# Weight buffers given back in halves, and layer 1's first tile scaled by a diagonal matrix in its transposes

### What does this kernel compute?

```python
def reference(x, ...):
    for layer in range(2):
        mix = nsa_mixer(x, ...) if layer % 2 == 0 else moba_mixer(x, w_in, w_out)
        x = layer_norm(alpha * x + mix, ln_g[layer, 0], ln_b[layer, 0])
        ffn = grouped_moe(x, router_w, router_bias, w_gate[layer], w_up[layer], w_down[layer])
        x = layer_norm(alpha * x + ffn, ln_g[layer, 1], ln_b[layer, 1])
def layer_norm(x, g, b):
    return (x - mean) * rsqrt(var + eps) * g + b
def moba_mixer(h, w_in, w_out):
    q, k, v = split(h @ w_in, 3) ...            # w_in: 1024 x 3072
def grouped_moe(...):                           # per expert e, 16 of them
    he = silu(xt @ w_gate[e]) * (xt @ w_up[e])  # 1024 x 512 each
    out += (he @ w_down[e]) * gate[:, e:e + 1]  # 512 x 1024
```

### What was edited?

Four things are altered; the rest of the code is as before.

1. Chunks 11 to 16 (`HALF_FREED`) are loaded in halves, in pairs: (11, 12), (13, 14), (15, 16). The first halves wait for a new increment of `gate_part`, which PE gives halfway through the block that uses the buffer (pair 0's up, pair 0's down, pair 1's gate), the second halves for its end. `gate_part` counts 6 for a layer instead of 3.
2. The last pair's down chunks are loaded in quarters (`load_last_down`), and `from_hidden` uses them quarter by quarter, each for both column halves: (k, w) = (0,0), (0,1), (1,0), ... where it was (0,0), (1,0), (0,1), (1,1), (2,0), ...
3. Layer 1's first tile is no longer shifted by DVE before its transposes. PE writes the shift `b`, transposed, into PSUM by eight fp32 products of the row of `b` in all partitions with one column of the identity; adds eight fp32 products of the scaled rows with `diag`, the identity times `rstd`, which POOL makes; and only then DVE shifts the rows themselves, late. Tile 0's transposes take banks 2 and 3, tile 1's 4 and 5. The `keep_warm` matmuls at this place go from 14 + 5 to 1.
4. In tile 0 of the first projection the products are ordered by kind: eight `xh * high`, eight `xl * high`, eight `xh * low`, with tile 1's transposes between the low ones. Low part 6 is made by DVE, the other seven by POOL.

```diff
+        HALF_FREED = range(SLOT + 3, SLOT + 9)
+        LASTDOWN = 6 * PAIRS - 2
+            def load_half_freed(n, freed):
+                for h in range(2):
+                    for what in (("moe", n), ("moe", n + 1)):
+                        if h == 0:
+                            sp.wait_ge(main.gate_part, FREED * l + freed)
+                        else:
+                            slot_free(what)
+                        c = slice(2 * D * h, 2 * D * (h + 1))
+                        sp.dma_start(in_slot(what)[:, c], ...[:, c]).then_inc(landing(what, h)[0], 16)
...
+            def load_last_down(l):
+                for q in range(4):
+                    for e in range(2):
+                        if q == 0:
+                            slot_free(what)
+                        c = slice(D * q, D * (q + 1))
+                        sp.dma_start(in_slot(what)[:, c], ...[:, c]).then_inc(last_quarter(l, e, q)[0], 16)
...
+            def first_tile_by_product():
+                for j in range(KJ):
+                    mm(to, xh[:, j, tok], FIRST_HI[1][j], start=(j == 0), stop=False)
+                for j in range(KJ):
+                    mm(to, xl[:, j, tok], FIRST_HI[1][j], start=False, stop=False)
+                for j in range(KJ):
+                    if j in (4, 6):
+                        transpose_half(1, j // 2 - 2)
+                    last = mm(to, xh[:, j, tok], first_lo_at(1, j), start=False, stop=(j == KJ - 1))
...
+            def shifts_of_first_tile():
+                pe.wait_ge(R.ln_in, rbase[0].ln_in + 32)
+                for j in range(KJ):
+                    mm(ps[:, xt_bank(1, 0) + j // 4, ...], lnw[:, 1, j * P:(j + 1) * P], ident[:, 0:1].to_broadcast([P, P]),
+                       start=(j % 4 == 0), stop=False, skip_group_check=True)
+            def scaled_first_tile():
+                pe.wait_ge(N.rstd, T + 1)
+                for j in range(KJ):
+                    last = mm(ps[:, xt_bank(1, 0) + j // 4, ...], X[:, 0, j * P:(j + 1) * P], diag[:, :],
+                              start=False, stop=True, skip_group_check=True)
...
-                    for e in range(2):
+                    for e in range(2 if i < PAIRS - 1 else 0):
                         pe.wait_ge(*landing(chunks[4 + e], 0))
...
-                keep_warm(4 if l == 0 else 1, (9, 14)[l])
-                transpose_x(l, 0)
-                keep_warm(4, (7, 5)[l])
+                    shifts_of_first_tile()
+                    scaled_first_tile()
+                    keep_warm(1, 1)
...
+                        if k == 1 and t == 0:
+                            step(last)
+                            last = tt(diag[:, :], ident, rstd[:, 0:1].to_broadcast([P, P]), ALU.mult)
...
-                layer_norm(1, 0, 4, R.ln_in, C.ln_in + 32)
+                ln_stats(1, 0)
+                dve.wait_ge(R.ln_in, C.ln_in + 32)
+                for w in range(2):
+                    ln_scale(0, w, 4).then_inc(N.x_ready, 1)
                 half_stats(1, 0, 6, main.comb, n + 2)
-                split_x(1, 0, (0,))
                 step(half_stats(1, 1, 6, main.comb, n + 4))
-                split_x(1, 0, (1,))
-                layer_norm(1, 1, 6, R.ln_in, C.ln_in + 32)
+                ln_stats(1, 1)
+                split_x(1, 0)
+                dve.wait_ge(N.rstd, T + 2)
+                for w in range(2):
+                    step(ln_scale(1, w, 6, ps[:, 6 + w, :]))
+                    ln_shift(1, w, ps[:, 6 + w, :]).then_inc(N.x_ready, 1)
+                dve.wait_ge(first_hi, KJ + BY_DVE + 1)
+                tt(first_lo_at(1, BY_DVE), to, FIRST_HI[1][BY_DVE], ALU.subtract).then_inc(first_lo_dve, 1)
                 split_x(1, 1)
+                for w in range(2):
+                    dve.wait_ge(L.xt, base[1].xt + w + 1)
+                    ln_shift(0, w)
```

More of the change, by code:

```diff
@@ L130, in build @@
         cmaskb = sb("cmaskb", [P, T, CS], BF16)
+        diag = sb("diag", [P, P])
         over = sb("over", [1, 2], I32)
@@ L849, in gather, with to_hidden @@
                 last.then_inc(rd.gathered, 1)
-            def to_hidden(to, xe, at, slots, done, parts=(), second=(), part_done=None):
+            def to_hidden(to, xe, at, slots, done, parts=(), second=(), part_done=None, part_at=()):
                 for j in range(KJ):
@@ L873, in transpose_hidden, with from_hidden @@
                 last.then_inc(rd.ht, 1)
-            def from_hidden(rd, slots, order, second=None):
-                for n, (k, w) in enumerate(order):
-                    if second and n == 4:
-                        for to in second:
-                            pe.wait_ge(*landing(to, 1))
+            def from_hidden(rd, slots, half_done=None, quarters=None):
+                for k, w in ((k, w) for k in range(FJ) for w in range(2)):
+                    if half_done and (k, w) == (2, 0):
+                        last.then_inc(half_done, 1)
+                    if quarters and w == 0:
+                        for e in range(2):
+                            pe.wait_ge(*quarters(e, k))
                     for e in range(2):
@@ L944, in experts @@
                     if i < PAIRS - 1:
-                        from_hidden(rd, slots[4:6], [(k, w) for k in range(FJ) for w in range(2)])
+                        from_hidden(rd, slots[4:6], rd.gate_part if i == 0 else None)
                     else:
-                        from_hidden(rd, slots[4:6], [(k, w) for h in range(2) for w in range(2) for k in (2 * h, 2 * h + 1)],
-                                    chunks[4:6])
+                        from_hidden(rd, slots[4:6], quarters=lambda e, q: last_quarter(l, e, q))
                     if more:
@@ L970, in spare_round @@
                     pe.wait_ge(rd.ht_sb, n1)
[L971 removed]
+                    from_hidden(rd, [ring[:, 4], ring[:, 5]])
                     combine(rd, 0, (pe.snap(2 * i + 2 * PAIRS * rho + 1), pe.snap(2 * i + 2 * PAIRS * rho + 2)))
@@ L1416, in _ @@
                 if l == 0:
-                    first_unit_lo(range(4, KJ))
+                    first_unit_lo((4, 5, 7))
                 else:
```

95 lines of the change are left out of this document (73 added, 22 removed).

### What does the profiler show before the change?

How to read it: one execution, slowest core, us unless ns; L and a number is a source line. 1 busy time by engine, 2 the same in 40 slices (tenths; PEclk the granted TensorE clock), 3 DMA queues, 4 the chain that set the end, 5 groups by cost and what they waited for, 6 DMA issues and landing times.

```text
span 745.8 us, 9008 instructions
## 1 busy us (share of the span) xinstructions
PE 722.0 (97%) x3693; PEld 388.7 (52%) x3693; DVE 282.9 (38%) x527; ACT 201.0 (27%) x459; POOL 111.1 (15%) x91
## 2 busy tenths in 40 slices
PE   8999999999999999999899999999999999999994
PEld 5877766774344344343347887656434434434331
DVE  4385675363222121122155785636322212112214
ACT  5343689232110110110033546513210011011101
POOL 0011378312000000000043221401200000000001
PEclk9999999999999999999999999999999999999997
DMA  9999800167999999999999964016799999999992
GB/s 329 311 382 422 366 1 1 58 245 299 356 430 431 427 427 427 428 427 420 421 388 387 413 230 185 30 57 239 301 362 431 431 423 432 423 430 425 421 420 107
DMA packets 42700, 245.06 MB, mean 329 GB/s; under 512 B 5920, under 2 KB 10144, under 8 KB 29344
## 3 DMA queue, kind: packets, MB, share of 16 engines
q1 hardware_dynamic: 42656, 244.43, 81.5%
HBM read 243.37 MB, written 1.05 MB: 328 GB/s over the span
## 4 chain that ended last, share of the span: by engine, by line
PE 81%; DMA 9%; DVE 5%; ACT 2%; POOL 1%; issue 1%; SPq 0%; DVEq 0%
PE ps L861 25%; PE ps L882 13%; DMA ring<-in_w_up 8%; PE ps L781 5%; PE ps L583 4%; PE ps L585 4%; PE ps L584 4%; PE ps L846 3%; PE ps L892 3%; PE ps L674 2%; PE ps L660 2%; PE ps L699 2%; PE ps L837 1%; DMA ring<-in_w_in 1%; ACT R L1166 1%
## 5 line engine op out<-in xcount | busy, mean ns | idle before, releaser
L861 PE MATMUL ps<-ring,R 128*64 128x512 f32 x928 | 227.1, 595 | 0.4 <-DMA ring<-in_w_up 0.4
L861 PEld LDWEIGHTS ps<-ring,R 128*64 128x64 f32 x928 | 70.6, 137 | 108.8 <-issue 107.2
L882 PE MATMUL ps<-ring,R 128*64 128x512 f32 x448 | 113.4, 595 | 0.6 <-issue 0.6
L1117 ACT ACTIVATE wh<-ps,small 128x512 fp32r<-128x512 f32 x32 | 22.0, 688 | 266.2 <-PE ps L882 264.6
L1453 DVE TENSOR_TENSOR wl_r<-ring,wh 128x512 fp32r<-128x512 f32 x72 | 55.7, 791 | 42.6 <-ACT wh L1095 42.2
L882 PEld LDWEIGHTS ps<-ring,R 128*64 128x64 f32 x448 | 35.0, 137 | 67.7 <-issue 65.2
L1679 DVE SCALAR_TENSOR_TENSOR wl_r<-ps,small,wh 128x512 fp32r<-128x512 f32 x32 | 24.0, 751 | 105.3 <-ACT wh L1117 104.6
L583 PE MATMUL ps<-wh,xh_r 128*128 128x512 f32 x144 | 57.7, 400 | 1.1 <-DVE wl_r L1453 1.0
L1095 ACT CAST wh<-ring 128x512 fp32r<-128x512 f32 x72 | 44.5, 624 | 49.2 <-PE ps L585 48.2
L1668 DVE TENSOR_TENSOR R<-R,ps 128x512 f32<-128x512 f32 x16 | 17.2, 1074 | 105.6 <-PE ps L861 105.6
L585 PE MATMUL ps<-wh,xl 128*128 128x512 f32 x144 | 56.2, 391 | 0.0
(11 more groups left out here) (223 smaller groups left out, 995.4 us busy)
## 6 DMA issues: line engine op xcount, KB each, us to landing
ring<-in_w_gate SPq DMA_DIRECT2D x28, 2048.0 KB, 18.4
ring<-in_w_up SPq DMA_DIRECT2D x22, 2048.0 KB, 18.6
ring<-in_w_down SPq DMA_DIRECT2D x22, 2048.0 KB, 20.8
ring<-in_w_in SPq DMA_DIRECT2D x21, 1024.0 KB, 14.2
ring<-in_w_out SPq DMA_DIRECT2D x8, 1024.0 KB, 14.7
R<-in_w_up SPq DMA_DIRECT2D x4, 2048.0 KB, 17.8
R<-in_w_down SPq DMA_DIRECT2D x4, 2048.0 KB, 20.1
ring<-in_w_gate SPq DMA_DIRECT2D x8, 1024.0 KB, 26.1
```

Source lines behind the costliest of these rows:

```text
L861: last = mm(ps[64 * e:64 * e + 64, to, :], xe[:, j, at + 64 * e:at + 64 * e + 64], slots[e][:, j * UNIT:(j + 1) * UNIT], start=(j == 0), s ...
L882: last = mm(ps[64 * e:64 * e + 64, 2 + w, :], hT[:, k, 64 * e:64 * e + 64], slots[e][:, at:at + UNIT], start=(k == 0), stop=(k == FJ - 1))
```

### What were the times without the change?

| | us |
|---|---|
| median of 3 runs | 746.95 (745.62 to 748.08) |
| the profiled execution | 747.59, its span 745.8 |
| PE busy | 722.0 (97% of the span) |
| DVE, ACT, POOL busy | 282.9, 201.0, 111.1 |
| bytes read | 243.37 MB, 328 GB/s over the span |

### Did it help?

New time over old: 0.9928, so faster.

| | before | changed |
|---|---|---|
| median on one chip (7 runs each) | 748.46 us (745.62 to 749.94) | 741.85 us (741.37 to 746.05) |
| ratio | | 0.9928, 95% interval 0.9904 to 0.9953 |
| profiled execution | 747.59, span 745.8 | 741.85, span 740.0 |

The forecast was 741.6 us, with a range of 739.0 to 745.4. The ratio is that of the means (748.2 and 742.9, 5.3 us apart; the medians are 6.6 apart). Applied to 746.95, from which the forecast was counted, it gives 741.6, and its interval 739.8 to 743.4. So the change is faster by 0.5 to 1.0%. That forecast and measurement agree to a tenth is luck, since the interval is 3.6 us wide.

What follows compares the result with a forecast made beforehand. The prediction took PE to bound the kernel nearly everywhere, with 3.54 us lost waiting for DMA and 1.5 us of waits between the layers. Its terms, -3.5 + 0.2 - 2.0 = -5.3 us from 746.95, gave 741.6 us, range 739.0 to 745.4.

Steps and rivals of the forecast that it cites:

- stream, layer 0: Layer 0's experts: chunks 11 to 16 in halves put the weight stream ahead, removing 2.26 us of PE's DMA waits.
- stream, layer 1: Layer 1's experts: the same halves remove PE's 1.28 us wait before the second half of pair 7's up block.
- boundary, with the order of the last down block: Between the layers: second unit starts 2.0 us earlier, less 0.1 us for layer 0's new last down order.
- order of the last down block, layer 1: Layer 1's end: column half 0 ends later, pushing `combine` of half 1 back by about 0.1 us.
- the four waits: PE's DMA waits in the last pairs: 0.41, 0.52 and 1.33 us in layer 0, 1.28 in layer 1.
- The hole: DMA after pair 0: 361 and 367 GB/s instead of 430, with nothing started between 180.25 and 187.26 us.
- the lead: Weight stream: ahead by 2.6 us in layer 0 and 2.3 in layer 1, against needs of 2.26 and 1.28.
- Rival C: Weight stream: the lead is lost again on the way, only the boundary gains, 745.2 us; chance 0.12.
- The cover that the quarters were to give: Last down block: if the stream is less far ahead, 1.8 us of PE work hangs on the last piece, not 3.5.
- the three marks: Between the layers: scaled products 2.0 us after last `combine` ends; first product 5.2, second unit 17.7 after half 1's `combine` starts.
- Rival B: Between the layers: late hand-overs leave the boundary only 0.3 us of gain, 743.4 us; chance 0.18.
- Rival D: Between the layers: the clock falls with eighteen filler matmuls less; chance 0.04 together with other slowings.

Runs made afterwards that it cites:

- e2: The changed kernel without the halved and quartered loads, so the boundary change alone on the old weight stream: 745.68 us, ratio 0.9968.
- e5: The kernel before without its 14 and 5 filler matmuls between the layers: span 743.8 us, boundary 28.63 us against 28.58 with filler.
- e1: The kernel before plus only the stream changes (chunks 11 to 16 in halves, last down in quarters), boundary code unchanged: 744.53 us, ratio 0.9951.
- e3: The changed kernel with the last pair's down chunks again in halves and in the old order: 743.13 us in one run.
- e9: The changed kernel, quarters kept, with the last down block's steps reordered so column half 0 is ready after six steps instead of seven: 741.62 us in one run.
- e7: The changed kernel with POOL making tile 1's `rstd` before low part 3 instead of behind it: 744.39 us, boundary 26.09 us.
- e8: The changed kernel with DVE making low part 6 before its wait for tile 1's `rstd`: boundary 26.10 us; no total time given.
- e11: The e6 kernel once more and timed, with tile 0's products by piece in the changed kernel: median 750.41 us over ten runs, ratio 1.0031.
- e4: The changed kernel with only chunks 11 and 12, of 11 to 16, loaded in halves: 743.76 us in one run.
- e12: The e11 kernel without alignment of PE's instructions ahead of each layer's last down block: four runs 741.61 to 744.40 us, six 748.39 to 750.48, ratio 0.9988.
- e6: The changed kernel with tile 0's products ordered by piece (high, low, rest for each j) instead of by kind: 749.69 us, boundary 27.50 us.

### Why was the prediction right?

By its own terms:

| term | predicted | measured |
|---|---|---|
| stream, layer 0 | -2.26 | -2.53 |
| stream, layer 1 | -1.28 | -1.39 |
| boundary, with the order of the last down block | -2.0 + 0.1 | -2.04 |
| order of the last down block, layer 1 | +0.1 | +0.09 |
| start, not part of the change | 0 | +0.10 |
| sum | -5.3 | -5.8 |

**The stream.** The step from waits to gain held: what PE had lost to DMA it got back. It got 0.38 us more than the four waits; the prediction had allowed up to 0.1 beside each. The hole, its cause in the queue and the new starts were right (chunk 11 at 183.93, predicted 183.7; 13 at 193.79, predicted 193.6; 15 at 201.95, predicted 201.8). No DMA wait is left, so the lead covers the need. But the size rested on one execution, and that was luck. The earlier trace rows are at the upper end of what the old stream loses: in layer 0 e2 lost 1.1 us less and e5 1.4 us less. The time of e1 over ten runs bears the size out all the same, 3.7 us below before, but only with an interval of 2.5 to 4.9. Rival C is refuted by e1. The new increments of `gate_part` are six in the kernel, not twelve; the 0.6 us that the prediction names as their bound is that of six.

**The last down chunks.** Their order costs what was predicted (0.12 to 0.13 at the boundary and 0.10 to 0.11 at the end, in e3 and e9), by the same mechanism: `combine` of half 1 starts 8.89 us after the start of the block instead of 8.66, and ends at 9.96 instead of 9.85. The cover that the quarters were to give was not needed.

**The boundary.** Two of the three marks came out nearly to the tenth: scaled products 1.95 us after the last `combine` ends (2.0 predicted), second unit 17.66 us after `combine` of half 1 starts (17.7). The first product came sooner, at 4.87 (5.2). Single steps were off and cancelled out, which is luck. The chain that the prediction read before the change had one link wrong: the transposes waited for the filler to end, not for the shift, as e1 and e5 show, so that 0.5 us of the old way was the filler's. The shifts took 2.05 instead of 1.9, `diag` 0.40 instead of 0.5; while the last high parts came PE lost 0.2 us (383.86 to 385.90, less eight times 0.229) instead of 0.6; low part 6 took 1.33 us instead of 0.7, in the chain that e7 shows to decide, and PE waited 0.34 for it. The prediction took 2.0 instead of 2.2 "for hand-overs left out", and 2.8 as the best case; e8 and e7, which get 0.44 and 0.45 us by using DVE's idle time or taking it away, show where a part of the rest lay. Rival B, 0.3 us from the boundary, is refuted by e2's stretch of 26.45.

**The clock.** Rival D, that the granted clock falls when eighteen filler matmuls are gone, did not come in the changed kernel (1.00 from 380 to 420 us). In the kernel before without filler it did fall, to 0.50 from 384 to 388 us (e5), and yet the boundary took only 0.05 us longer: the slow work takes the place of the filler and of waits that are there anyway. Where no such waits stand it was not free: in e11, with a clock of 0.50 behind the gap, the down block took 2.5 us longer.

### What carries over to other kernels?

A stream that runs ahead of the engine pays for a hole in it much later (here 361 GB/s from 186 us on, and 1.33 us of wait at 365.75): look for the window with the low GB/s, not at the wait, and do not count on more than the need, since in layer 1 the lead beyond it bought nothing (e4). The need differs between executions (in layer 0 from 1.1 to 2.5 us), so take it from several. Judge a gain of half a microsecond by the stretch between two marks that both kernels share, because totals differ by two microseconds for reasons elsewhere. A filler in front of real work can hold it up (0.48 us in e5): look at what ends just before that work starts. And when a time jumps after an edit that could not do it, look for "issue" of several microseconds on the engine's timeline (5.49 in e11, 5.84 in e12), and see whether it moves when something that is not the work is taken out, as the alignment was in e12.

### What did the runs show of the hardware?

- PE can stand for 5.15 to 5.84 us with "issue" as the only cause that the profile gives (e6, e11, e12), ahead of the last down block of layer 1 in e6 and e11, and between the layers in e12, where the alignment was taken out. Of e12's ten times six are longer by the like. That is as much as the whole change gains.
- The same subtraction on DVE took 0.79 us in e8, 0.92 in e7 and 1.33 in the changed kernel, which makes it 3.7 us later than e8 (18.98 us after the start of the last down block, against 15.27), while POOL's subtractions run (three in 3.79 us); and `rstd` on POOL took 1.02 in e8 against 0.57. No run here shows why.
- Sixteen fp32 records of 128x128 take 1.98 to 2.05 us, 0.13 each, as the upper bound from the transposes had it, while sixteen with 16 columns take 1.69: eight times the columns cost 0.3 to 0.4 us in all.
- In the changed kernel transfers of 1 MB on the one queue moved 417 (350 to 360 us) to 423 GB/s (186 to 206), and the last quarters with the first halves (0.5 and 1 MB, 182 to 186 us) 411.
- In e5 the granted clock was 1.00 from 381 to 382 us and 0.52 from 382 to 383, while PE stood idle (2.73 us in all). The transposes and six products ran at 0.50, and from 389 us on it was 1.00 again.
